# ScalarE in the start of a two-layer diffusion step: Silu of the conditioning vectors ahead of the sixteen bias loads

## The chip, the cores and the metric

One core of a Trainium2 chip runs the whole program. The metric is the device time of one execution in microseconds, the median of several runs. Names of engines in the profile: PE is TensorE (PEld its weight loads), DVE is VectorE, ACT is ScalarE, POOL is GpSimd, SP is SyncE, which here only issues loads. A trailing q (ACTq, SPq) marks an instruction of that engine that issues a DMA.

## The reference, cut to what matters

128 context tokens and 256 latent tokens of width 2048 pass through two layers, the first with (neighbourhood) attention, the second with a gated DeltaNet. Each layer is modulated by a conditioning vector, one for the context tokens (`c_ctx`) and one for the latent tokens (`c`):

```
def ada_mod(cond, w, b):
    m = (jax.nn.silu(cond) @ w + b)[..., None, :]
    return jnp.split(m, 3, axis=-1)
...
        shift, scale, gate = ada_mod(c, ada_w[i], ada_b[i])
        h = rmsnorm(x, norm_w[i]) * (1 + scale) + shift
...
        bias = rpb[:, dr_idx[None, :, None], dc_idx[:, None, :]]
        s_loc = jnp.where(col_in[:, None, :], s_loc + bias.astype(jnp.float32)[None], -jnp.inf)
```

`ada_w` is 2 x 2048 x 6144 in float32. Before any token can be projected, the shift and the scale of layer 0 are needed, which are 32 of its 48 output tiles of 128 columns. The relative position bias `rpb` is first used in the attention of layer 0.

## The kernel before, in words

**One program, five instruction streams.** The code of each engine is written out by hand; `PHASES` lists the stages in order, and `run` gives each engine its part of each stage. At the start of its part an engine waits in `barrier` until all steps that the others recorded (with `done`) before that stage are made. The barrier of `squares0` and `ada` therefore waits for the steps of the stage `start`, of which the last on ScalarE is `cond`; a DMA issue is no step, and no barrier waits for it.

**The weights** are one long stream of halves of 512 KB (128 partitions x 1024 elements) through four slots of the tile `raw`. SP issues them in `load` (L547), in order; the load into a slot waits until the half that was in it is used (`consumed`). At the start all four slots are free, so four halves are loaded at once, and the fifth waits for the first to be used.

**Stage `start`.** ScalarE issues seven small loads (L815), the conditioning vectors as rows, broadcast to all partitions (`cond_rows`, L818, 2 MB), the tokens (`x`, which lies in the tile `y`, L819, 3 MB), and then the relative position bias: 16 loads (4 query rows x 4 key rows, L828), each 64 partitions x 16 heads x 64 elements, so 1,024 rows of 256 bytes. Then it waits for the small loads (`small_in`, which counts `cond_rows` too but neither `x` nor `bias`) and runs Silu on `cond_rows` (L830) and on `cond` (L831).

**Stage `squares0`.** ScalarE squares the 16 rows of `x` (L801) into two buffers, and POOL adds each to a sum (L1375), one after the other. POOL then waits for the small loads and for all 16 bias loads and adds the column mask to the bias in place, in two operations (`mask_bias`, L1397).

**Stage `ada`.** 64 halves of `ada_w`, in four groups of 16 (`ADA_HALVES`), are multiplied by the conditioning vectors. In each group VectorE takes 10 halves, each by two SCALAR_TENSOR_TENSOR operations against `cond_rows` (L1071, one per vector), and TensorE takes 6, by eight matmuls of two columns each against `cond` (L571). Six pairs of one half for each come first, then four halves for VectorE alone. A group ends with three small operations on `mods` (L1096, L1098, L1090). `squares0` and `ada` are ahead of each other on no engine: ScalarE and POOL are in the first while VectorE and TensorE are in the second.

**Stages `norm0` and `mod0`.** TensorE sums the squares over the partitions (`total`, L565), after a barrier for all of `squares0`, POOL's two mask operations included, and ScalarE makes `rstd` of it (L806, L809). `mod0` needs `rstd` and all of `mods`; only then can the projections of the first head begin, in the stage `na`.

Of the kernel before, what the change touches and what calls it, by code (L numbers as in the profile page):

```python
# [27 lines left out]
ACT = mybir.ActivationFunctionType  # L28
# [31 lines left out]
SMALL_LOADS = 8  # L60
# [17 lines left out]
class Steps:  # L78
# [10 lines left out]
    def done(self, engine, name, instruction):  # L89
        names = self.order.setdefault((self.phase, engine), [])  # L90
        if name not in names:
            names.append(name)
        return instruction.then_inc(self.sems[engine], 1)
# [142 lines left out]
def emit(nc, known, dram):  # L236

    steps = Steps(known)
    done = steps.done

    with ExitStack() as ctx:  # L241
        def sb(name, shape, dt=F32):
            return ctx.enter_context(nc.sbuf_tensor(name, shape, dt))

        def sem(name):
            return ctx.enter_context(nc.semaphore(name))
# [14 lines left out]
        cond = sb("cond", [P, KT, 2])  # L261
# [47 lines left out]
        cond_rows = region.take("cond_rows", [P, 2, D_MODEL])  # L309
# [29 lines left out]
        for c in range(CHUNKS):  # L339

            inv["mtr", c] = Region(region.at - scratch_at).take(f"inv_mtr{c}", [P, 4, P], F32R)
            for name in ("c", "mt"):
# [18 lines left out]
        s = {n: sem(n) for n in ("tensor_steps", "scalar_steps", "vector_steps", "pool_steps", "hi_ready",  # L361
                                 "halves_done", "evacuated", "small_in", "x_in", "x_out", "bias_in", "k_out",
                                 "pool_waits", "v_out", "cache_k_in", "cache_v_in", "x0_in", "state_in", "state_out", "y_out")}
# [428 lines left out]
        def _(act):  # L792
# [18 lines left out]
            def start(act, phase, turn):  # L811
                small = [(cond[:], "cond"), (ada_b[:], "ada_b"), (consts[:], "consts"), (norm_w[:], "norm_w"),
                         (conv_w[:], "conv_w"), (alog_dt[:, 0:2], "alog_dt"), (dn_norm_w[:], "dn_norm_w")]
                for dst, name in small:
                    act.dma_start(dst, dram[name]).then_inc(s["small_in"], 16)  # L815

                rows = bass.AP(dram["cond_rows"].tensor, 0, [[0, P], [1, 2 * D_MODEL]])
                act.dma_start(cond_rows[:].rearrange("p g k -> p (g k)"), rows).then_inc(s["small_in"], 16)  # L818
                act.dma_start(x, dram["x"]).then_inc(s["x0_in"], 16)  # L819


                for row in range(ROWS):
                    for keys in range(ROWS):
                        rel = bass.AP(dram["rpb"].tensor, (ROWS - 1 - row + keys) * GRID_W * BIAS_W + GRID_W - 1,
                                      [[BIAS_W - 1, GRID_W], [(2 * ROWS - 1) * GRID_W * BIAS_W, NA_HEADS], [1, GRID_W]])
                        dst = bias[(row % 2) * GRID_W:(row % 2 + 1) * GRID_W, row // 2, :,
                                   keys * GRID_W:(keys + 1) * GRID_W]
                        act.dma_start(dst, rel).then_inc(s["bias_in"], 16)  # L828
                act.wait_ge(s["small_in"], 16 * SMALL_LOADS)
                done("act", "cond_rows", nc.scalar.activation(cond_rows[:], cond_rows[:], ACT.Silu))  # L830
                done("act", "cond", nc.scalar.activation(cond[:], cond[:], ACT.Silu))  # L831

            def modulate(act, phase, turn):
                layer = 0 if phase == "mod0" else 1
# [202 lines left out]
            def final(act, phase, turn):  # L1037
                for k in range(KT):
# [5 lines left out]
                act.wait_ge(s["state_out"], 16 * DN_K_HEADS)  # L1044

            run(act, "act", {"start": start, "squares0": squares_of_x, "norm0": norm, "mod0": modulate, "na": na, "ysplit0": y_high, "out0": out,
                             "norm1": norm, "mod1": modulate, "ba": ba, "dnP": dn,
                             "dn0": dn, "ysplitA": y_high, "outA": out, "dn1": dn, "dnE": dn,
# [559 lines left out]
```

## Time and profile before

| | us |
|---|---|
| median of 3 runs | 3036.15 |
| lowest and highest run | 3036.01, 3039.63 |
| span of the profiled execution | 3035.0 |
| PE busy in it | 2776.8 (91%) |
| DVE busy | 1887.6 (62%) |
| ACT busy | 1375.1 (45%) |
| POOL busy | 577.0 (19%) |

The span runs from the first instruction of the profiled execution to its last; it is 1.15 us below the median of the runs. The page gives shares over the whole span. For one change in the first microseconds the timeline of those says more: it lists instructions in order of time with their start, the time that they took together and, in brackets, the idle time of the engine before them and what ended it. Times in it count from the start of the span.

### The profile page before, as it was taken

The numbers are of one execution on the slowest core, as the hardware profiler recorded it, in microseconds if no ns is written. First come the engines' busy times: TensorE is split into PE (matmuls) and PEld (weight loads), VectorE is DVE, ScalarE is ACT, GpSimd is POOL, SyncE is SP. The second block draws the span as 40 slices with busy tenths as digits, with TensorE's granted clock in tenths as the row PEclk, the third lists the DMA queues.
The fourth block names the chain that finished last, engine by engine and source line by source line (L and its number), as shares of the span: only waits on it lengthen the run. The fifth ranks groups of instructions, "written<-read, shape, count | busy, mean of one in ns | idle before, by whom it ended". The sixth has DMA issues, their size and how long they took to land. (4 is left out here: it accounts for less than half of the span.)

```text
span 3035.0 us, 51975 instructions
## 1 busy us (share of the span) xinstructions
PE 2776.8 (91%) x17133; PEld 2680.1 (88%) x17133; DVE 1887.6 (62%) x3054; ACT 1375.1 (45%) x2263; POOL 577.0 (19%) x716
## 2 busy tenths in 40 slices
PE   2459999999998799999999999898999999998797
PEld 2458999999998789999999999898999999997797
DVE  3888888888843555666566656435556655665333
ACT  1033344334333545565556555324555655555422
POOL 3312222222111121122112211102211221122011
PEclk9999999999999799999999999999999999999799
DMA  8556666666643222112112222333211221121042
GB/s 239 189 198 223 232 229 229 227 233 231 220 146 117 104 81 70 65 66 69 63 65 68 69 67 66 132 124 111 74 58 66 69 69 62 62 73 45 4 165 91
DMA packets 115499, 362.09 MB, mean 119 GB/s; under 512 B 29056, under 2 KB 31232, under 8 KB 114560
## 3 DMA queue, kind: packets, MB, share of 16 engines
q1 hardware_dynamic: 69408, 252.74, 24.4%
q0 software_dynamic: 21200, 87.04, 8.6%
q10 hardware_dynamic: 24848, 21.76, 2.6%
q8 instruction: 24, 0.39, 0.1%
q14 instruction: 19, 0.16, 0.0%
HBM read 345.76 MB, written 15.73 MB: 119 GB/s over the span
## 5 line engine op out<-in xcount | busy, mean ns | idle before, releaser
L445 PE MATMUL bank<-h_hi,w_hi 128*128 128x384 f32 x2576 | 964.4, 374 | 49.0 <-DVE h_lo L1106 34.3
L447 PE MATMUL bank<-h_hi,w_lo 128*128 128x384 f32 x2576 | 872.8, 339 | 0.0
L446 PE MATMUL bank<-h_lo,w_hi 128*128 128x384 f32 x2576 | 870.1, 338 | 0.0
L413 DVE TENSOR_TENSOR w_lo<-raw,w_hi 128x1024 fp32r<-128x1024 f32 x418 | 542.3, 1299 | 436.1 <-ACT w_hi L405 399.6
L405 ACT ACTIVATE w_hi<-raw 128x1024 fp32r<-128x1024 f32 x418 | 442.1, 1060 | 457.2 <-PE bank L447 428.9
L445 PEld LDWEIGHTS bank<-h_hi,w_hi 128*128 128x128 f32 x2576 | 491.6, 191 | 72.2 <-issue 45.4
L446 PEld LDWEIGHTS bank<-h_lo,w_hi 128*128 128x128 f32 x2576 | 492.5, 191 | 13.5 <-issue 7.2
L447 PEld LDWEIGHTS bank<-h_hi,w_lo 128*128 128x128 f32 x2576 | 488.3, 190 | 0.0
L1071 DVE SCALAR_TENSOR_TENSOR ada_terms<-raw_ada,cond_rows 128x1024 f32<-128x1024 f32 x256 | 312.7, 1221 | 11.2 <-DMA raw_ada<-in_late 6.7
L445 PE MATMUL bank<-y_hi,w_hi 128*128 128x384 f32 x768 | 262.8, 342 | 29.2 <-DVE y_lo L1176 22.0
L446 PE MATMUL bank<-y_lo,w_hi 128*128 128x384 f32 x768 | 261.8, 341 | 0.0
L447 PE MATMUL bank<-y_hi,w_lo 128*128 128x384 f32 x768 | 261.7, 341 | 0.0
L1462 POOL TENSOR_TENSOR qk_sq<-conv 128x386 f32<-128x386 f32 x34 | 27.6, 831 | 942.4 <-PE bank L716 908.6
L571 PE MATMUL bank<-cond,raw 128*128 128x2 f32 x384 | 84.8, 354 | 107.1 <-DMA raw<-in_stream 56.5
L571 PEld LDWEIGHTS bank<-cond,raw 128*128 128x128 f32 x384 | 83.3, 331 | 108.5 <-DMA raw<-in_stream 57.9
L1264 DVE SCALAR_TENSOR_TENSOR conv<-padded,conv_w,conv 128x386 f32<-128x386 f32 x256 | 169.2, 661 | 13.1 <-DVE conv L1264 9.0
L445 PEld LDWEIGHTS bank<-y_hi,w_hi 128*128 128x128 f32 x768 | 147.6, 192 | 31.4 <-issue 23.2
L934 ACT ACTIVATE inv_g<-bank 128x512 fp32r<-128x512 f32 x240 | 143.2, 597 | 46.8 <-PE bank L774 41.5
L1071 DVE SCALAR_TENSOR_TENSOR ada_terms<-raw,cond_rows 128x1024 f32<-128x1024 f32 x80 | 125.3, 1567 | 53.3 <-ACT cond L831 32.5
L1347 DVE SCALAR_TENSOR_TENSOR inv_d<-bank,twice 128x512 fp32r<-128x512 f32 x144 | 96.0, 686 | 100.2 <-PE bank L766 100.2
L1410 POOL DMA_DIRECT2D raw_ada<-in_late x128 | 68.8, 538 | 448.8 <-DVE ada_terms L1071 357.6
L446 PEld LDWEIGHTS bank<-y_lo,w_hi 128*128 128x128 f32 x768 | 147.5, 192 | 0.0
(216 smaller groups left out, 4410.7 us busy)
## 6 DMA issues: line engine op xcount, KB each, us to landing
raw<-in_stream SPq DMA_DIRECT2D x482, 512.0 KB, 3.3
raw_ada<-in_late POOLq DMA_DIRECT2D x128, 512.0 KB, 3.7
x_kept<-y POOLq DMA_DIRECT2D x2, 3072.0 KB, 9.8
y<-x_kept POOLq DMA_DIRECT2D x2, 3072.0 KB, 10.2
bias<-in_rpb ACTq DMA_DIRECT2D x16, 256.0 KB, 6.2
S<-in_state ACTq DMA_DIRECT2D x16, 256.0 KB, 2.6
out_state_out<-s_out ACTq DMA_DIRECT2D x16, 256.0 KB, 2.1
y<-in_x ACTq DMA_DIRECT2D x1, 3072.0 KB, 21.0
```

The costliest lines, as they stand in the source:

```text
L405: nc.scalar.activation(w_hi[:, mk % SPLIT_SLOTS, :], raw[:, raw_n % RAW_SLOTS, :], ACT.Copy)\
L413: nc.vector.tensor_tensor(w_lo[:, mk % SPLIT_SLOTS, :], raw[:, raw_n % RAW_SLOTS, :], w_hi[:, mk % SPLIT_SLOTS, :].bitcast(F32), ALU.subtr ...
L445: nc.tensor.matmul(bank[:, 0:T], w_hi[:, slot, w], hi[:, kt, :], start=kt == 0, stop=False)
L446: nc.tensor.matmul(bank[:, 0:T], w_hi[:, slot, w], lo[:, kt, :], start=False, stop=False)
L447: last = nc.tensor.matmul(bank[:, 0:T], w_lo[:, slot, w], hi[:, kt, :], start=False, stop=kt == KT - 1)
L571: mm = nc.tensor.matmul(bank[:, 2 * tile:2 * tile + 2], weights[:, j * P:(j + 1) * P], cond[:, kt, :], start=kt == 0, stop=kt == KT - 1)
L934: done("act", name, nc.scalar.activation(dst, src, ACT.Copy))
L1071: i = nc.vector.scalar_tensor_tensor(ada_terms[:], weights, 1.0, cond_rows[:, g, half * HALF:(half + 1) * HALF], ALU.mult, ALU.mult, accum ...
L1264: i = nc.vector.scalar_tensor_tensor(dst, src, w, dst, ALU.mult, ALU.add)
L1347: done("dve", f"{name}_{c}", nc.vector.scalar_tensor_tensor(inv["d", c][:], src, -1.0, ident if name == "res" else two, ALU.mult, ALU.add))
L1410: pool.dma_start(raw_ada[:, k % 2, :], dram["late"][bass.ds(8 * turn + k, 1)].rearrange("a p f -> p (a f)"))\
L1462: done("pool", f"square{n}", nc.gpsimd.tensor_tensor(qk_sq[:, n, :], conv[:, n, :], conv[:, n, :], ALU.mult))
```

## The change

ScalarE's part of the stage `start` is written in another order. The wait for the small loads and both Silu operations stand ahead of the loop that issues the sixteen bias loads, and no longer behind it. No instruction is added or removed.

```
                 act.dma_start(x, dram["x"]).then_inc(s["x0_in"], 16)
 
 
+                act.wait_ge(s["small_in"], 16 * SMALL_LOADS)
+                done("act", "cond_rows", nc.scalar.activation(cond_rows[:], cond_rows[:], ACT.Silu))
+                done("act", "cond", nc.scalar.activation(cond[:], cond[:], ACT.Silu))
+
                 for row in range(ROWS):
                     for keys in range(ROWS):
...
                         act.dma_start(dst, rel).then_inc(s["bias_in"], 16)
-                act.wait_ge(s["small_in"], 16 * SMALL_LOADS)
-                done("act", "cond_rows", nc.scalar.activation(cond_rows[:], cond_rows[:], ACT.Silu))
-                done("act", "cond", nc.scalar.activation(cond[:], cond[:], ACT.Silu))
```

On ScalarE, from the last loads that come ahead in both (`cond_rows` and the tokens, tile `y`) to the first square, the order before is:

```order
L818 DMA cond_rows<-in_cond_rows 128x4096
L819 DMA y<-in_x 128x6144
L828 DMA bias<-in_rpb 64x16x64 x16
L830 ACT_TABLE_LOAD
L830 ACTIVATE cond_rows<-cond_rows 128x4096 [waits small_in]
L831 ACTIVATE cond<-cond 128x32
L801 ACTIVATE squares<-y 128x384 [waits pool_steps,vector_steps,x0_in,scalar_steps,tensor_steps]
```

and in the changed kernel:

```order
L818 DMA cond_rows<-in_cond_rows 128x4096
L819 DMA y<-in_x 128x6144
L823 ACT_TABLE_LOAD
L823 ACTIVATE cond_rows<-cond_rows 128x4096 [waits small_in]
L824 ACTIVATE cond<-cond 128x32
L832 DMA bias<-in_rpb 64x16x64 x16
L801 ACTIVATE squares<-y 128x384 [waits pool_steps,vector_steps,x0_in,scalar_steps,tensor_steps]
```

The table load and the two Silu operations move ahead of the sixteen bias loads; the squares stay behind both.

On POOL, the stage `squares0` is the same in both but for line numbers, which are one higher in the changed kernel; shown is the changed kernel, where `shifted` holds the sum of squares:

```order
L1379 MEMSET shifted 128x384 [waits vector_steps,pool_steps,scalar_steps,tensor_steps]
L1376 ISA
L1376 TENSOR_TENSOR shifted<-shifted,squares 128x384 [waits scalar_steps,pool_steps] x16
L1398 TENSOR_TENSOR bias<-bias,consts 128x4096 [waits bias_in,small_in,pool_steps]
L1398 TENSOR_TENSOR bias<-bias,consts 128x4096
```

Nothing moved here: the sixteen additions follow ScalarE's squares, and the mask waits for the bias loads.

## Rows read from the trace of the kernel before

**Rows 1.** The profile's page, its first line.

```profile
span 3035.0 us, 51975 instructions
```

**Rows 2.** Waits from 50 to 175 us: who waited for whom, total us, times, longest us.

```profile
PE bank L571 <- ACT cond L831: 50.6, 1, 50.6
...
DVE ada_terms L1071 <- ACT cond L831: 32.5, 1, 32.5
ACT squares L801 <- POOL shifted L1375: 19.7, 14, 1.4
```

**Rows 3.** Timeline from 0 to 60 us: start us, us, instruction, idle before.

```profile
5.16 0.47 ACTq L819 DMA_DIRECT2D y<-in_x  x1
5.67 39.45 ACTq L828 DMA_DIRECT2D bias<-in_rpb  x16
17.79 0.23 DVE L1062 TENSOR_SCALAR twice<-consts 128x128 f32<-128x128 f32 x1 [16.00 <-DMA cond_rows<-in_cond_rows]
45.15 1.28 ACT L830 ACT_TABLE_LOAD   x1 [45.15 <-issue]
46.44 3.62 ACT L830 ACTIVATE cond_rows<-cond_rows 128x4096 f32<-128x4096 f32 x1
49.97 0.21 ACT L831 ACTIVATE cond<-cond 128x32 f32<-128x32 f32 x1
...
50.47 1.22 DVE L1071 SCALAR_TENSOR_TENSOR ada_terms<-raw,cond_rows 128x1024 f32<-128x1024 f32 x1 [32.46 <-ACT cond L831]
```

**Rows 4.** Timelines from 10 to 15 us and from 44 to 50 us: single bias issues.

```profile
6.40 14.82 ACTq L828 DMA_DIRECT2D bias<-in_rpb  x1
...
43.65 1.47 ACTq L828 DMA_DIRECT2D bias<-in_rpb  x1
```

**Rows 5.** Timeline from 60 to 210 us: ends of the groups, and `norm0`.

```profile
104.07 0.16 DVE L1090 TENSOR_TENSOR mods<-bank,ada_b 128x6 f32 x1
...
191.76 1.63 PE L565 MATMUL bank<-shifted,consts 128*128 128x384 f32 x2
...
196.68 0.52 ACT L809 ACTIVATE rstd<-logs 128x384 f32<-128x384 f32 x1
...
200.29 0.16 DVE L1090 TENSOR_TENSOR mods<-bank,ada_b 128x6 f32 x1
...
200.66 0.18 DVE L1113 TENSOR_SCALAR gain<-mods 128x32 f32<-128x32 f32 x1 [0.20 <-DVE mods L1090]
```

**Rows 6.** DMA from 26 to 48 us, with the queue of ScalarE (q10).

```profile
DMA packets 14560, 3.67 MB, mean 167 GB/s; under 512 B 14560, under 2 KB 14560, under 8 KB 14560
...
bias<-in_rpb ACTq DMA_DIRECT2D x13, 256.0 KB, 6.1
```

**Rows 7.** DMA from 104.1 to 136.3 us, SP's queue (q1): packets, MB, share.

```profile
q1 hardware_dynamic: 2304, 8.39, 77.0%
```

**Rows 8.** DMA from 7 to 9.4 us: SP's queue and ScalarE's, both at work.

```profile
q1 hardware_dynamic: 200, 0.75, 79.5%
q10 hardware_dynamic: 196, 0.16, 20.4%
```

**Rows 9.** Busy windows: us, then PE, PEld, DVE, ACT, POOL, clock, DMA share, GB/s.

```profile
50.50:81.60 31.10, 21.29 (x96) 20.86 (x96) 30.29 (x33) 8.02 (x16) 29.66 (x17) 1.00 0.62 220
81.60:101.10 19.50, 3.58 (x16) 3.49 (x16) 19.43 (x5) 0.00 (x0) 19.42 (x2) 1.00 0.16 54
104.20:136.40 32.20, 20.00 (x91) 19.71 (x92) 25.12 (x44) 0.00 (x0) 0.00 (x0) 1.00 0.77 261
```

**Rows 10.** Groups by line, 50.4 to 81.6, 81.6 to 101.1, 104.2 to 200.4 us.

```profile
L1071 DVE SCALAR_TENSOR_TENSOR ada_terms<-raw,cond_rows 128x1024 f32<-128x1024 f32 x17 | 31.2, 1837 | 33.3 <-ACT cond L831 32.5
...
L1397 POOL TENSOR_TENSOR bias<-bias,consts 128x4096 f32<-128x4096 f32 x2 | 19.4, 9727 | 0.1
...
L1071 DVE SCALAR_TENSOR_TENSOR ada_terms<-raw,cond_rows 128x1024 f32<-128x1024 f32 x60 | 73.5, 1225 | 20.0 <-DMA raw<-in_stream 18.2 <-issue 0.4
```

**Rows 11.** Source line L1375 over the whole span: ns min/median/max, first and last start.

```profile
L1375 POOL TENSOR_TENSOR shifted<-shifted,squares x48: 990/1020/1860, 50.9 to 3017.9; 128x384 f32<-128x384 f32 x48
```

## The prediction

> **What bounds the kernel now.** The page first, for the scale: the span is 3035.0 us [rows 1], so what happens in its first 50 us can be worth 1% or so and no more. Then the waits of the first stages [rows 2]: both engines that turn `ada_w` into modulation wait once, very long, for ScalarE's `cond`, TensorE 50.6 us and VectorE 32.5 us. Then the timeline, to see what ScalarE did meanwhile [rows 3]: from 5.67 us on, for 39.45 us, it issued bias loads; at 45.15 us came the table load, at 46.44 the Silu, and VectorE's first L1071 at 50.47. The data of the Silu were there long before: VectorE's `twice` waits for the same semaphore, `small_in`, and started at 17.79 us, released by `cond_rows`. So some 28 us of the start are ScalarE standing in its own DMA queue. Why an issue takes so long is seen in two single ones [rows 4]: the second bias issue was held for 14.82 us, while the 3 MB of `x`, issued just ahead on the same queue [rows 3], went out; the last took 1.47 us. ScalarE is held at the pace at which the DMA engines take its queue.
>
> Last, does a shift of `ada` reach the end? The last step of `ada` began at 200.29 us and `gain` of `mod0` followed at 200.66, with an idle time of 0.20 us ended by it, while `rstd` had started at 196.68 [rows 5]. VectorE in `ada` is what ends this part, and all later stages start behind it. None of them looks back at the start, so I let the rest of the program shift as a block.
>
> **The change, term by term.** *The Silu moved forward* (wait, table load, two ACTIVATEs). The table load does not wait for anything and falls into the wait. From the start of the Silu to VectorE's first L1071 it took 50.47 - 46.44 = 4.03 us [rows 3]. From 17.8 that gives 21.8 us: VectorE starts 28.6 us earlier. TensorE likewise, and SP gets its first free slot earlier by as much.
>
> *The same work behind it.* From its first L1071 to the last step of `ada` VectorE took 200.29 - 50.47 = 149.8 us [rows 3, 5]. In it are two stretches in which POOL slows it: with the sixteen additions one L1071 takes 1837 ns, and beside the mask VectorE finishes three in 21.3 us of which two lie fully in the 19.5 us; alone it takes 1225 ns [rows 9, 10]. These stretches (31.1 and 19.5 us) move with respect to `ada`, but POOL does the same 18 operations and VectorE meets the same delay wherever in `ada` they lie. Cost: nothing, as long as they end before `ada` does. If nothing else changed, `ada` would end at 21.8 + 149.8 = 171.7 us, and the gain would be 28.6 us.
>
> *The bias loads moved behind the Silu.* Sixteen issues, each 1,024 rows of 256 bytes; with `x` still on the same queue until about 21 us [rows 4], their packets start hardly later than before. But before, they had the DMA engines to themselves, as all four slots of `raw` were full and SP was held by VectorE. Now SP's stream runs beside them. Their size in DMA time: 14,560 packets in the 22 us from 26 to 48 [rows 6], 662 per us, and 16 x (1,024 + 16) = 16,640 packets in all, so 25.1 us of all sixteen engines. What the stream leaves free: one undisturbed group of 16 halves takes 32.1 us (a third of 200.29 - 104.07, [rows 5]), and its packets fill 77.0% of the engines [rows 7], 24.7 us; 7.4 us are free. The cost of the meeting is not in this trace, so I bound it. At best the bias uses only free time and the stream loses nothing: 0. At worst every microsecond of the bias is taken from the stream: 25.1 us. Nearest are the rows from 7 to 9.4 us, where both queues had work: 200 packets of SP's queue against 196 of ScalarE's, though SP's carried 0.75 MB and the others 0.16 MB [rows 8]. So the engines seem to take packets in turn, one for one, whatever their size, and the small ones cost the large ones little. By that, one half of the stream (2304 / 16 = 144 packets, [rows 7]) meets 144 bias packets, 144 / 662 = 0.22 us, and a group grows by 16 x 0.22 = 3.5 us, to 35.6. Per group the bias gets 3.5 + 7.4 = 10.9 us, so its 25.1 us need 2.3 groups, and the stream loses 2.3 x 3.5 = 8.0 us. I take this value.
>
> The Trainium skill (DMA: Bandwidth & Descriptors, Queues, rings and completion order) states the turns otherwise: an engine drains a whole packet of typically 9 to 17 descriptors from one ring before it switches, 64 at most. As an estimate from that page and [rows 6, 7], with 17 bias descriptors per half and engine the group would grow by 6.6 us, the loss would be 11.8 us and the time 3019. The counts in [rows 8] agree with both, since both queues there carried loads with few rows per engine.
>
> *ScalarE's squares and POOL's mask behind them.* The squares stay queued behind the sixteen issues, and these now go at the shared pace. The bias drains over 2.3 x 35.6 = 82 us, from 22 to about 104 us. The last issue before was over at 45.1 us and its load landed 6.1 us after its start at 43.65 [rows 4, 6]; at a third of the pace I let the last issue be over at about 95. Additions 31.1 us, mask 19.5 us [rows 9]: the mask ends at about 146, and `rstd` started 196.68 - 191.76 = 4.9 us after `total`, so is done within 5.5 us [rows 5]: 151 us, before the 180 us at which `ada` then ends. Hidden by `ada`, with nearly 30 us to spare; if that cover went, each microsecond would show.
>
> *TensorE's clock*: the granted clock is 1.00 (2.4 GHz) in all three windows [rows 9], and TensorE waits as often in `ada` as before. I count nothing.
>
> **Sum.** 28.6 earlier, less 8.0: 20.6 us. Against the profiled execution 3035.0 - 20.6 = 3014.4; the median of the runs lies 1.15 us above it: 3015.5 us.
>
> **The rivals.**
>
> *A, the small packets cost nothing.* For it: VectorE needs only 25.1 of 32.2 us of a group [rows 9], and a late half may be absorbed. Against it: L1071 waited 18.2 us for the stream in three groups [rows 10], so there is no half to spare. The gain is 28.6 us, the time 3007.5. It needs a bias that also drains fast: with only the 7.4 free microseconds of a group it would need 3.4 groups, until 131 us, the last issue would be over at about 122, and mask and `rstd` would end at about 122 + 31.1 + 19.5 + 5.5 = 178, a gain of only 22.
>
> *B, the queues take turns by whole loads.* A bias load has 65 packets per engine, a half of the stream 9. If the engines emptied one load before turning to the other queue, each half would wait for 1,040 / 662 = 1.57 us of bias, until all sixteen are gone. The stream then loses at most 25.1 us, and at least 24.7 + 25.1 - 32.1 = 17.7 us if its free time is used; in the middle 21.4, a gain of 7.2 and a time of 3029. For it: [rows 8] cannot exclude it. The page named above would give this at its limit of 64 descriptors. Against it: the size of a bundle would have to be far above that of the loads seen there.
>
> *C, SP's issues are held behind ScalarE's.* While ScalarE was held at its issues, SP had nothing to issue, so the trace does not show that both can go. If they can't, the stream restarts only when the last bias issue is over, at about 45 us, where before it could restart some 3 us after 50.47; gain about 8 us, time 3028. Against it: small loads of both queues went side by side from 7 to 9.4 us [rows 8].
>
> *D, slower: the bias starves.* If the bias got its turns only while the stream is moving, and little of the free time, it would be late: 60 halves x 144 = 8,640 packets by the end of `ada`, which without POOL beside it ends at about 164 us (four groups of 35.6, from 22); 8,000 packets are left, 12 us at 662 per us, so 176, and the last issue is over at about 171. Then sixteen additions at 1020 ns as when alone [rows 11], 16.3 us, the mask 19.5 and `rstd` 5.5: 212.6 us against 200.7 before. That is 12 us slower, 3048. It decides where the last bias issue ends later than 200.7 - 5.5 - 19.5 - 16.3 to 31.1, that is 145 to 159 us. Against it: at 77.0% [rows 7] the engines have 7.4 us free per group, and alone the bias filled them fully.
>
> *E, no change*: something not in these rows (the stream's rate after such a start, the projections' first weights) takes the place of `ada` as the bound. Nothing in the rows speaks for it; time 3036.
>
> **How the numbers follow.** The forecast, with a growth of a group between 1 and 7 us and so 3010 to 3022, gets 0.60; A 0.12; B 0.10; C 0.07; D 0.05; E 0.06. The range 3007.5 to 3029 takes in the forecast, A and the better half of B and C, 0.8 together, and reaches from a meeting that costs nothing to 21 of its 25.1 us. About 0.2% (6 us) is what a measurement of this kernel can tell from no change. Faster by more: 0.60 + 0.12 + most of B and C = 0.87; slower by more: D, 0.05; the same: E and the worst of B and C, 0.08.
>
> **What the changed profile would show.** Right: Silu at about 17.8 us and VectorE's first L1071 at 21.8; no long wait for `cond`; bias issues from 21.6 us on, each well over 1.47 us, the last over between 80 and 110; the undisturbed start of `ada` with groups of 34 to 37 us; POOL's mask ending near 146; `gain` at about 180 and everything later the same distance behind it. Wrong: a Silu later than 19 us (then the term of 28.6 falls); SP's stream at rest until the last bias issue (C); halves of the stream 3.5 us apart beside the bias (B); `total` on TensorE released by POOL's mask (D); a later stage longer than before (E).

## The result, and the profile after

| us | before | changed |
|---|---|---|
| median of 13 runs each | 3038.84 | 3029.96 |
| lowest and highest run | 3035.89, 3041.81 | 3020.34, 3033.15 |
| span of the profiled execution | 3035.0 | 3030.0 |

The ratio is 0.9966, with a 95% interval of 0.9957 to 0.9975: 0.34% faster, some 10 us. It was forecast as faster, but by 20.6 us; 3029.96 lies just above the range (3029). The runs of the changed kernel spread over 13 us, those of before over 6; why those of the changed kernel differ more is not known. The forecast time was laid off from a median of before of 3036.15 (3 runs); 13 runs gave 3038.84, which is 2.7 of the 14.5 us between the forecast (3015.5) and the measured time. The gain itself is about half of the one forecast.

The timeline of the changed kernel from 0 to 60 us answers to [rows 3]:

```profile
5.95 1.28 ACT L823 ACT_TABLE_LOAD   x1 [5.95 <-issue]
18.37 3.62 ACT L823 ACTIVATE cond_rows<-cond_rows 128x4096 f32<-128x4096 f32 x1 [11.14 <-DMA cond_rows<-in_cond_rows]
18.37 0.23 DVE L1063 TENSOR_SCALAR twice<-consts 128x128 f32<-128x128 f32 x1 [16.58 <-DMA cond_rows<-in_cond_rows]
...
22.40 1.23 DVE L1072 SCALAR_TENSOR_TENSOR ada_terms<-raw,cond_rows 128x1024 f32<-128x1024 f32 x1 [3.80 <-ACT cond L824]
```

The first step went as forecast. The table load lies in the wait, the Silu starts at the same instant as `twice`, and VectorE begins `ada` at 22.40 us instead of 50.47: 28.07 us earlier.

The timeline further on, to 200 us, with the last operation of each group of `ada`, the mask and `total`, answers to [rows 5]:

```profile
66.54 0.17 DVE L1091 TENSOR_TENSOR mods<-bank,ada_b 128x6 f32 x1
...
108.05 19.43 POOL L1398 TENSOR_TENSOR bias<-bias,consts 128x4096 f32<-128x4096 f32 x2
...
127.82 0.16 DVE L1091 TENSOR_TENSOR mods<-bank,ada_b 128x6 f32 x1
...
160.63 0.16 DVE L1091 TENSOR_TENSOR mods<-bank,ada_b 128x6 f32 x1
...
184.45 1.63 PE L565 MATMUL bank<-shifted,consts 128*128 128x384 f32 x2
...
193.31 0.16 DVE L1091 TENSOR_TENSOR mods<-bank,ada_b 128x6 f32 x1
...
193.68 0.18 DVE L1114 TENSOR_SCALAR gain<-mods 128x32 f32<-128x32 f32 x1 [0.20 <-DVE mods L1091]
```

`gain` comes at 193.68, where it was at 200.66: of the 28.07 us, 6.98 are left, 21.1 are lost inside `ada`. The first group, with POOL idle, took 66.54 - 22.40 = 44.1 us, and an undisturbed group of before 32.1: 12 lost. The second, with additions and mask, took 127.82 - 66.54 = 61.3, where the disturbed one of before took 104.07 - 50.47 = 53.6: 7.7 lost. The last two took 1.4 us more than before. The mask ended at 127.5 us, far ahead of `total`.

What the first group waited for is in the groups by line from 22.4 to 66.5 us, which answers to [rows 10]:

```profile
L1072 DVE SCALAR_TENSOR_TENSOR ada_terms<-raw,cond_rows 128x1024 f32<-128x1024 f32 x20 | 24.5, 1225 | 22.6 <-DMA raw<-in_stream 18.4 <-ACT cond L824 3.8
```

VectorE's operations are no slower (1225 ns), but it waits 18.4 us for the stream in this one group, as long as in three groups of before. The DMA queues from 26 to 66 us, packets, MB and share, answer to [rows 7] and [rows 8]:

```profile
q1 hardware_dynamic: 1989, 7.28, 70.2%
q10 hardware_dynamic: 9689, 2.44, 41.9%
```

SP's queue moves 7.28 MB in 40 us, 182 GB/s, where it moved 8.39 MB in 32.2. Beside its 1,989 packets ScalarE's queue got 9,689, nearly five to one. This count is not the size of a turn: it also holds the bias packets that the prediction let through in the free time of the stream. By the prediction's own group of 35.6 us, with 10.9 us of bias in it, these 40 us would have held 2,589 and some 8,110 packets, three to one. Set against that, the bias got a fifth more and the stream a quarter less. (The two shares exceed 100%, so packets of one engine overlap in time.) Two single issues, from the timelines of SP and of ScalarE from 44 to 50 us, answer to [rows 4]:

```profile
45.29 0.33 SPq L547 DMA_DIRECT2D raw<-in_stream  x1
```

```profile
43.46 6.98 ACTq L832 DMA_DIRECT2D bias<-in_rpb  x1
```

ScalarE is held for 6.98 us at one bias issue, and SP issues a half in 0.33 us in the middle of it: the one queue does not hold the issues of the other.

### The profile page after: what moved, and what is told of

It is laid out like the page before. It is cut to its first block and busy times, and to the rows that moved or that the text cites. A ratio compares the mean times of both kernels' runs of the same rounds, so it can differ in the third digit from the quotient of the medians.

```text
span 3030.0 us, 51975 instructions
## 1 busy us (share of the span) xinstructions
PE 2777.2 (92%) x17133; PEld 2680.3 (88%) x17133; DVE 1883.3 (62%) x3054; ACT 1375.5 (45%) x2263; POOL 574.7 (19%) x716
## 5 line engine op out<-in xcount | busy, mean ns | idle before, releaser
L447 PEld LDWEIGHTS bank<-y_hi,w_lo 128*128 128x128 f32 x768 | 147.6, 192 | 0.0
```

Of the source, the lines that this page charges most:

```text
L447: last = nc.tensor.matmul(bank[:, 0:T], w_lo[:, slot, w], hi[:, kt, :], start=False, stop=kt == KT - 1)
```

## The experiments

Times are medians, each with its ratio to runs of the kernel before on the same chip in the same job. The loss is the difference in ratio to e1, in us (1% is 30.4 us). The intervals are 3 to 6 us wide to either side, so that two rows less than some 6 us apart are not told from each other. The last column is taken from one trace of each: the time from VectorE's first operation of `ada` to `gain`, 200.66 - 50.47 = 150.2 us in the kernel before. It leaves out all later stages and when the Silu began, which differed from trace to trace (16.1 to 18.8 us in those of the table). The traced execution can lie at the edge of its kernel's runs: it was the fastest of e2 and the slowest of e13.

| | ratio (95% interval) | us | loss against e1 | `ada` in the trace |
|---|---|---|---|---|
| changed kernel | 0.9966 (0.9957 to 0.9975) | 3029.96 | 19 | 171.3 |
| e1 no bias loads | 0.9903 (0.9889 to 0.9918) | 3011.02 | | 152.1 |
| e2 loads cut in 2 | 0.9965 (0.9953 to 0.9977) | 3029.74 | 19 | 168.1 |
| e3 loads cut in 4 | 0.9960 (0.9944 to 0.9976) | 3028.20 | 17 | 168.6 |
| e4 2 loads, rows of 16 KB | 0.9912 (0.9898 to 0.9926) | 3013.19 | 3 | 154.3 |
| e5 256 B, aligned | 0.9939 (0.9923 to 0.9956) | 3021.11 | 11 | 164.7 |
| e6 512 B, aligned | 0.9933 (0.9917 to 0.9950) | 3019.21 | 9 | 162.4 |
| e7 1 KB, aligned | 0.9912 (0.9895 to 0.9928) | 3014.43 | 3 | 158.3 |
| e8 interleaved with squares | 0.9948 (0.9932 to 0.9965) | 3023.86 | 14 | 170.7 |
| e9 as e5, 4 bytes later | 0.9969 (0.9959 to 0.9979) | 3031.48 | 20 | 173.9 |
| e10 old order, rows of 16 KB | 0.9924 (0.9908 to 0.9941) | 3014.69 | 6 | 153.9 |
| e11 squares first | 0.9934 (0.9918 to 0.9951) | 3018.83 | 9 | 157.4 |
| e12 squares first, aligned 256 B | 0.9946 (0.9927 to 0.9965) | 3022.37 | 13 | 166.5 |
| e13 stream moved 8 MB | 0.9962 (0.9950 to 0.9974) | 3026.54 | 18 | 173.4 |
| e14 squares first, rows of 16 KB | 0.9908 (0.9890 to 0.9927) | 3010.68 | 2 | 151.8 |

**e1: is it the bias loads at all?** The loop of loads and POOL's wait for them are gone; POOL clears the tile, and the kernel leaves out the position bias:

```
-                for row in range(ROWS):
...
-                        act.dma_start(dst, rel).then_inc(s["bias_in"], 16)
...
+                for r in range(2):
+                    done("pool", f"clear{r}", nc.gpsimd.memset(bias[:, r, :, :], 0.0))
```

> The changed order without the sixteen bias loads (GpSimd clears the bias instead, so the attention has no position bias but for the mask). Theory T (the engines serve the two queues in turn, a whole load at a time, so a stream half waits for one bias load of 1.57 us) and theory S (the bias packets slow the stream by their sheer number and bytes, whatever the size of a load) agree: with no bias in flight the first group of ada takes 32 to 33 us where POOL is not at work, gain of mod0 starts 27 to 29 us earlier than the 200.66 us of before, and the time is 26 to 29 us below before. A rival that puts the lost 21 us on anything else than the bias loads (VectorE, a late stream for another reason) expects a gain of 10 us as in the changed kernel.

3011.02 us. The timeline of e1 has `gain` at

```profile
173.20 0.18 DVE L1107 TENSOR_SCALAR gain<-mods 128x32 f32<-128x32 f32 x1 [0.20 <-DVE mods L1084]
```

27.5 us earlier than before. Without the bias the change is worth all that the prediction gave to the move of the Silu (28.6), and the bias loads beside the stream take 19 us of it back.

**e2 and e3: does a half wait for one whole load?** The changed kernel's loss of 21.1 us fits rival B so well (21.4, a time of 3029) that B had to be tried. e2 (and e3 with 4 heads) cuts each load:

```
+                        for h in range(0, NA_HEADS, 8):
...
-                                      [[BIAS_W - 1, GRID_W], [(2 * ROWS - 1) * GRID_W * BIAS_W, NA_HEADS], [1, GRID_W]])
+                                          [[BIAS_W - 1, GRID_W], [(2 * ROWS - 1) * GRID_W * BIAS_W, 8], [1, GRID_W]])
```

> The changed kernel with each bias load cut into two of 8 heads (32 loads of 512 rows of 256 bytes, the same bytes and packets). T: a stream half waits for 0.79 us instead of 1.57, of which some 0.46 is free time of the stream; halves come 2.3 to 2.5 us apart instead of 2.9, over some 32 halves; loss 10 to 14 us, a time 14 to 18 us below before; the last bias issue at about 100 us instead of 79. S: the size of a load does not matter, a time about 9 us below before, halves 2.9 us apart, last issue at about 80 us.

> The changed kernel with each bias load cut into four of 4 heads (64 loads of 256 rows). T: a stream half waits for 0.39 us, which its free time hides, so halves come 2.0 to 2.2 us apart while the bias is in flight; but the bias then needs some 60 halves, the last issue is over at 130 to 150 us, and squares, additions and mask end at 180 to 195 us, behind ada, and total on TensorE waits for POOL: a time between 0 and 13 us below before. S: as the changed kernel, 9 us below before, last issue at about 80 us.

3029.74 and 3028.20, as the changed kernel. The queues of e2 from 26 to 66 us:

```profile
q1 hardware_dynamic: 2126, 7.75, 70.6%
q10 hardware_dynamic: 10950, 2.72, 41.5%
```

Five to one again. T expected the last bias issue at about 100 us in e2 and at 130 to 150 in e3. In the timelines from 10 to 230 us it is over at 74.1 and 79.9, where it was over at 79.3 in the changed kernel:

```profile
21.79 52.28 ACTq L834 DMA_DIRECT2D bias<-in_rpb  x28
```

```profile
21.73 58.16 ACTq L834 DMA_DIRECT2D bias<-in_rpb  x58
```

Theory T, and with it rival B, falls: it had the right time for a wrong reason. The times alone would not have told: T allowed 14 to 18 us below before in e2, whose interval reaches 14.3, and 0 to 13 in e3, which came 12 below.

**e4: the same bytes in few packets.** The bias lies in memory as the tile needs it, expanded by copying on the host, as the kernel does with its other inputs, and outside the measured time; the original layout is a table that the loads expand.

```
-                for row in range(ROWS):
...
+                for r in range(2):
+                    act.dma_start(bias[:, r, :, :], dram["rpb"][r]).then_inc(s["bias_in"], 16)
```

> The changed kernel with the bias laid out in memory as the tile needs it: 2 loads of 2 MB in rows of 16 KB (8 per engine), the same bytes, 256 packets instead of 16,384. T and S both expect a small loss, since these bytes take some 11 us of all engines instead of 25: T a stream that is held twice for about 5 us, loss 5 to 11, S a loss of 2 to 8 us. Time 18 to 27 us below before; VectorE's first L1072 at 22 us, squares from about 24 us on.

3013.19 us: 4.2 MB in 256 rows cost 3 us, which the intervals do not tell from nothing, and 19 us in 16,384 rows.

**e5, e6, e7 and e9: how many packets, and where they start.** All four read the layout of e4. e5 is cut into the changed kernel's sixteen loads:

```
+                        act.dma_start(bias[at:at + GRID_W, row // 2, :, keys * GRID_W:(keys + 1) * GRID_W],
+                                      dram["rpb"][row // 2, at:at + GRID_W, :, keys * GRID_W:(keys + 1) * GRID_W])\
+                            .then_inc(s["bias_in"], 16)
```

e6 takes two key rows per load, e7 one head (1 KB per partition). e9 is e5 with one element ahead of the array, and the loads' addresses written out to match:

```
+    rpb = np.concatenate([np.zeros(1, np.float32), wide.reshape(-1), np.zeros(63, np.float32)])
```

> Sixteen loads of 1,024 rows of 256 bytes as in the changed kernel, but from a layout in memory that already holds the bias as the tile needs it, so each row starts at a multiple of 256 bytes and no two rows overlap. Theory U (the stream loses what 16,384 packets take of the engines, whatever they read): time within 3 us of the changed kernel, 19 us above e1. Theory V (the loss comes from where the rows are read: in the changed kernel they start at 4-byte multiples and overlap): loss against e1 of 8 us or less, a time of 3012 to 3019.

> The same layout, eight loads with rows of 512 bytes (8,192 packets, the same bytes). U: the engine time of the bias falls from 25 us to some 13 to 15 us, loss against e1 8 to 13 us, time about 3021. V: no more than e5, which would be near e1 already.

> The same layout, 32 loads of 128 rows of 1 KB (4,096 packets, the same bytes). U: engine time some 11 to 12 us, loss against e1 3 to 8 us, time about 3016, near e4 (3013). V: as e5.

> e5 with one change: the same sixteen loads of 1,024 rows of 256 bytes from the same layout, but the whole array begins 4 bytes later, so that no row starts at a multiple of 256 bytes; the rows still do not overlap. Theory M (a row that lies across a boundary makes the stream's own packets slower): the time goes back from 3021 to that of the changed kernel, 3028 to 3031, mean packets of the stream beside the bias 240 ns or more (254 in the changed kernel, 206 in e5). Theory N (the 8 us between the changed kernel and e5 come from several loads reading the same small table): 3019 to 3023 as e5, packets near 206 ns.

Both theories of e5 hold a part. e5 recovers some 8 us without changing the number or the size of a row, more than U allowed and less than V; with rows of 1 KB (e7) the loss falls to 3 us, no more than e4's, and e6 lies between, not told from e5. The last column has the same order: 171.3, 164.7, 162.4, 158.3 and 154.3 us for the changed kernel, e5, e6, e7 and e4. e9 settles e5: moved by 4 bytes, it is back at 3031.48, and theory N falls. The DMA queues from 26 to 66 us, e5 first, then e9:

```profile
q1 hardware_dynamic: 2099, 7.67, 62.4%
q10 hardware_dynamic: 12445, 3.14, 52.0%
```

```profile
q1 hardware_dynamic: 1968, 7.18, 70.7%
q10 hardware_dynamic: 9439, 2.38, 41.8%
```

With aligned rows both queues move more in the same 40 us. With unaligned ones the stream's own packets fill more time: 70.7% of the engines for 7.18 MB against 62.4% for 7.67 MB, though nothing about them changed: on average 230 ns against 190 for one packet. (The 254 and 206 ns of the expectation are from 28 to 60 us and leave out the one packet in nine that is under 512 bytes; e9's figure taken so is 254.) e9 has nearly the changed kernel's numbers (1,989 and 9,689). The Trainium skill (DMA: Bandwidth & Descriptors, How a descriptor splits into AXI transactions) says that a row that does not start at a multiple of 256 bytes is fetched in more pieces, with bytes that are thrown away; these two runs agree in direction, with ratios 9 us apart. That the stream's packets, which did not change, took longer is what the runs add. e11 and e12 below do not agree.

**e8 and e11: other places for the same loads.** In e8 each load is issued behind one square:

```
                     done("act", f"square{k}", nc.scalar.activation(squares[:, k % 2, :], x[:, k, :], ACT.Square))
+                    row, keys = divmod(k, ROWS)
...
+                    act.dma_start(dst, rel).then_inc(s["bias_in"], 16)
```

In e11 the loop of loads stands unchanged behind the sixteen squares.

> The changed kernel with the original 256-byte rows, but each bias load issued behind one square of ScalarE instead of all sixteen ahead of the squares, so that the bias is in flight while GpSimd's additions slow VectorE down anyway (1.84 us instead of 1.22 per operation, stream share 62%). If the stream's loss is DMA time, it is partly hidden there: gain at gain of mod0 12 to 18 us, time 3018 to 3027. If the loss were a delay of each half that VectorE feels in any case, the two would add up as before and the time stays at 3030.

> The changed kernel with the sixteen bias loads (original rows of 256 bytes) behind all sixteen squares. The additions then run from about 24 us beside VectorE, the bias is in flight from about 50 us on, mask later, at 110 to 130 us. If the stream's loss goes with the bias wherever it flies, the loss is 15 to 20 us as in the changed kernel: a time of 3024 to 3031; no gain from the order of squares and loads as such, unlike e8, in which the two overlap (3024).

e8's time came in its range (3023.86), but its interval overlaps that of the changed kernel, and its trace does not bear out the reason. In the timelines from 10 and from 140 to 230 us,

```profile
20.76 1.23 DVE L1071 SCALAR_TENSOR_TENSOR ada_terms<-raw,cond_rows 128x1024 f32<-128x1024 f32 x1 [3.80 <-ACT cond L830]
...
191.43 0.18 DVE L1113 TENSOR_SCALAR gain<-mods 128x32 f32<-128x32 f32 x1 [0.20 <-DVE mods L1090]
```

`gain` is 9.2 us earlier than before, where 12 to 18 were expected, and `ada` took 170.7 us, as in the changed kernel (171.3). That part of the loss is hidden behind POOL's additions is not shown. e11 missed: 3018.83, a loss of 9 us where 15 to 20 were expected. Its bias loads were issued from 51.4 us on, and the queues of e11 from 60 to 100 us read

```profile
q1 hardware_dynamic: 2163, 7.87, 64.2%
q10 hardware_dynamic: 12126, 3.06, 50.5%
```

which are nearly e5's numbers, with unaligned rows.

**e12 and e13: why do unaligned rows cost less there?**

> e11 with the aligned rows of e5. e11 had the bias in flight from 53 us on and lost about 9 us against e1, where the changed kernel lost 19; its stream packets took 210 ns on average beside the bias, not 254. If rows that lie across a boundary slow the stream's packets only beside the halves that are in flight early, then the alignment does nothing here: 3016 to 3021 as e11. If alignment and the place behind the squares are separate savings, they add: 3009 to 3014, at the level of e1.

> The changed kernel with sixteen unused halves (8 MB) put ahead of the stream in memory, so that the halves beside the bias lie at the addresses that e11 had beside it. If the cost of the rows hangs on where in memory the stream is at that moment, the time falls from 3030 to about 3019 and the stream's packets to about 210 ns. If it hangs on anything else (the time of the execution, what else is at work), it stays at 3027 to 3032 with about 254 ns.

e12 is e11 with e5's loads; e13 the changed kernel with

```
-                sp.dma_start(raw[:, slot, :], dram["stream"][bass.ds(n, 1)].rearrange("a p f -> p (a f)"))\
+                sp.dma_start(raw[:, slot, :], dram["stream"][bass.ds(n + 16, 1)].rearrange("a p f -> p (a f)"))\
```

and sixteen unused halves ahead of the stream. e12 took 3022.37, above the range of either reading and not told apart from e11 by the intervals: no gain from alignment is seen behind the squares. Its stream in fact moved less from 60 to 100 us than e11's:

```profile
q10 hardware_dynamic: 11826, 2.98, 59.2%
q1 hardware_dynamic: 1753, 6.36, 58.2%
```

and `ada` was the longer for it. The first operation of VectorE in `ada` and `gain`, e11 first, then e12 (timelines from 10 and from 140 to 230 us):

```profile
21.03 1.23 DVE L1072 SCALAR_TENSOR_TENSOR ada_terms<-raw,cond_rows 128x1024 f32<-128x1024 f32 x1 [3.80 <-ACT cond L831]
...
178.42 0.18 DVE L1114 TENSOR_SCALAR gain<-mods 128x32 f32<-128x32 f32 x1 [0.20 <-DVE mods L1091]
```

```profile
21.89 1.23 DVE L1071 SCALAR_TENSOR_TENSOR ada_terms<-raw,cond_rows 128x1024 f32<-128x1024 f32 x1 [3.80 <-ACT cond L830]
...
188.42 0.18 DVE L1113 TENSOR_SCALAR gain<-mods 128x32 f32<-128x32 f32 x1 [0.20 <-DVE mods L1090]
```

That is 157.4 against 166.5 us: in this one pair of traces the aligned rows were the slower ones.

e13 took 3026.54, with 1,992 and 9,437 packets from 26 to 66 us, near the changed kernel's (its median is 0.5 us below the range expected; the intervals overlap). The place of the stream in memory, moved by this much, is not the cause. Why unaligned rows cost some 9 us ahead of the squares and nothing that was seen behind them stays open.

**e10: does the order matter, once the loads are cheap?** The kernel before, Silu last, with e4's loads:

> The kernel before, with the Silu still behind the bias loads, but with the bias in e4's layout, 2 loads with rows of 16 KB. If ScalarE is held by the number of packets it has queued (2,048 rows of 256 bytes before it was held), two loads of 128 rows hold it by no more than 1 to 2 us in all, the Silu starts when small_in comes, at 18 to 19 us, and the time is that of e4, 3012 to 3016: the order then does not matter. If it is held by bytes, or until the tokens are out, the Silu starts at 21 to 30 us and the time is 3016 to 3026.

3014.69 us. Its timeline from 0 to 60 us:

```profile
6.24 0.96 ACTq L823 DMA_DIRECT2D bias<-in_rpb  x2
7.23 1.28 ACT L825 ACT_TABLE_LOAD   x1 [7.23 <-issue]
18.80 3.62 ACT L825 ACTIVATE cond_rows<-cond_rows 128x4096 f32<-128x4096 f32 x1 [10.29 <-DMA cond_rows<-in_cond_rows]
```

Both loads are issued in 0.96 us with the tokens' 3 MB still ahead of them on the queue; in the kernel before the second load was held 14.82 us at the same place [rows 4]. What holds ScalarE is not the bytes in its queue but, with this shape of load, the number of rows. The order, worth 10 us with small rows, is worth 1.5 us by the medians or 3.6 by the ratios with large ones (e4 against e10), within their intervals; the Silu starts at 18.80 us here and at 17.60 in e4.

**e14: the version to which this points.** e4 with the loads behind the squares.

> The candidate for the best version: Silu first, squares second, then the bias in two loads with rows of 16 KB. e4 (loads ahead of the squares) stood at 3013, e1 (no loads) at 3011. The loads need some 10 us of all engines in either place; behind the squares they meet a stream whose four slots are full: 3010 to 3014, not told from e4 unless by more than 3 us.

3010.68 us, ratio 0.9908: better than both kernels (0.92% below before), level with e1, and not told from e4.

## Why the prediction was wrong

**What bounded the start, and the Silu moved forward: right.** The Silu started at 18.37 instead of 17.8 us, VectorE at 22.40 instead of 21.8; the term of 28.6 measured 28.07 in the trace, and 29 in e1 as a whole. One detail was wrong: the bias issues began at 18.38 us, beside the running Silu, and not at 21.6 behind it.

**All later stages shift as a block: right within some 2 us.** `gain` came 6.98 us earlier, the end of the span 5.0.

**The bias loads beside the stream: the step that failed.** The prediction took packets in turn, one for one, from [rows 8], so that the small ones cost the large ones little: a group grows by 3.5 us, the stream loses 8.0 in all. In the changed kernel the first group grew by 12 us; the loss was 21.1 us in the trace, and 19 us against e1. Both ends of the bound (0 and 25.1) held; the choice between them did not. Two things came in its place.

The first is that packets got slower. The prediction gave a packet the time that it had in the trace of before. At those times the packets from 26 to 66 us would have filled 9,689 / 662 = 14.6 us for the bias and 1,989 / 2,304 x 24.7 = 21.3 us for the stream, 36 us together, though by the profile the engines were busy nearly all of the 40 us; the forecast has 12.2 and 27.8. So, as an estimate from these rows, of the 6.4 us that the stream lacks some 4 went to nobody and 2.4 to the bias. The start of the rows off a 256-byte boundary accounts for 8 to 9 us of the loss (e5 against the changed kernel and e9; 7 to 9 in the traces).

The second is that the bias got more packets for each packet of the stream than the forecast's turns allow, nearly five where it has three. With aligned rows it got more still (12,445 to 2,099), and the first group of e5 was as long (64.20 - 20.16 = 44.0 us); its loss is lower because the bias was through sooner. So the 11 us of e5 lie near the 8.0 of the forecast by luck. Of them 8 by the ratios, 6 in the traces, go with the shortness of the rows (e5 against e7); what is left, 3 us by the ratios, is what the bytes cost at most.

Why [rows 8] did not carry over is open. Those were loads with 8 rows per engine, and the bias loads have 64; but e3, with 16, was at nearly five to one as well (10,660 packets to 2,198).

**The estimate with turns of 17 descriptors**, by the Trainium skill (DMA: Bandwidth & Descriptors, Queues, rings and completion order: 11.8 us, 3019), missed as well, on the same side by less: a group grew by 12 us, not by 6.6. e2 and e3 show no trace of turns by load.

**Squares, additions and mask hidden: right.** The squares began at 79.5 instead of 95 us and the mask ended at 127.5 instead of 146, since the bias took more from the stream and was itself through sooner. That is one account, in part: some of what the stream lost, the bias gained. Rival D was further away than forecast.

**The rivals.** A (no cost) is e1's world and did not come. B had the time and not the mechanism, so its time was luck. C is excluded by SP's issue of 0.33 us inside ScalarE's hold of 6.98. E did not come: it is faster clear of noise.

**The range.** Its upper end left out the last 4 of the 25.1 us that its own bound allowed; with a cost that no row showed at that size, it should have gone to the end, 3033. The band of the forecast is a little off too: by the prediction's own sum a growth of 7 us per group gives 3020, not 3022.

## What to carry to other kernels

An engine that issues a load of thousands of short rows is held at the pace of the DMA engines, so nothing that others wait for should stand behind it; but moving it past is only half the gain, since the same packets then meet the stream that the move let loose. Ask what the hold was hiding, and do not price small packets at their bytes: until measured, their full time on the engines is the bound to plan with (here 19 of 25.1 us were lost, 11 with aligned rows). Changing the shape of the loads alone, to rows of 16 KB (e10), gained more than twice as much as the order (23 us against 10, by the ratios), and left the order worth less than the intervals can show.

## What was not expected of the hardware

- Rows of 256 bytes that start 4 bytes off a 256-byte boundary slowed the transfers of another queue: 3031.48 against 3021.11 us, in programs that otherwise do the same (e9, e5).
- The same unaligned rows cost 9 us rather than 19 when issued some 33 us later (e11), and there alignment gained nothing (e12; in the traces it lost 9 us). The place of the stream in memory did not explain it (e13).
- ScalarE began to issue bias loads while its ACTIVATE was running; this row of the changed kernel's timeline from 0 to 60 us starts 0.01 us behind the Silu, which took 3.62 us:

```profile
18.38 8.07 ACTq L832 DMA_DIRECT2D bias<-in_rpb  x3
```
